# One indirect add of 4 KB pieces for each expert block, in place of two of 2 KB, in a Trainium2 encoder layer

## The chip, the cores and the metric

The kernel runs on all 8 cores of one Trainium2 chip. Each core has two of the sixteen sequences and works alone: nothing is exchanged between cores. The metric is the device time of the slowest core in microseconds, as the median of several runs. The profile is of one further execution, taken on its slowest core (core 3).

## The reference, cut to what matters

One encoder layer on x of 16 x 2048 x 1024 in float32. A mixing half (dilated attention, a gated convolution and cross-attention, merged by gates and projected) gives a new x. The second half is a mixture of experts: each token goes to two of 32 experts, and what they give is added to x.

```python
x = x + merged @ w_out
h2 = rmsnorm(x, g_ffn)
...
def expert_block(args):
    tok, wt, ex = args
    xb = hf[tok]
    y = (silu(xb @ w_gate[ex]) * (xb @ w_up[ex])) @ w_down[ex]
    return y * wt[:, None]
...
out = zeros((n, d)).at[row_tok].add(ys.reshape(n_rows, d))
```

## The kernel before, in words

A core handles 4096 tokens. For each of its two sequences it runs five stages with barriers between them: norm, attention, memory attention with convolution, merge, and output projection. The last one (`outproj`) works on tiles of 128 tokens: TensorE multiplies, VectorE adds the residual into `x1t` (L1173), and the SyncE queue stores x1t to the output (L1521), the normed rows `h2b` to a DRAM scratch `h2s` (L1513), and loads the next `xres` (L1509). The output is two DRAM tensors, out0 and out1, which hold the two halves of the 1024 columns as rows of 512 float32 (2 KB), so each tile is stored by two transfers. The host joins the halves. VectorE may overwrite an x1t buffer once both stores of two tiles earlier have landed.

After routing, the expert stage runs over 95 blocks of 128 rows, each with one expert. Five weight slots of 3 MB (`wall`), six buffers for gathered rows (`xg`), and four for results (`yt`) are in use. For a block b:

- GpSimd's queue issues, in this order, all indirect transfers: the gather of the rows of block b + 6 (`load_x`, L1439), the weights of block b + 5 (`load_w`, L1432), and the adds of block b into the output (`add_y`, L1447). The weights are really moved only where the slot's expert changes; elsewhere every row index is out of bounds, so the transfer is issued and moves no weights.
- TensorE transposes the rows (L637), does gate, transposes the activations (L659), does up and down (all through the helper line L386); ScalarE does silu (L894) and copies the first half of the result into yt, scaled by the row's weight (L906); VectorE multiplies (L1299) and copies the second half (L1305).
- Two blocks can hold the same token, and an add reads the output row and writes it back. So adds to the same bytes are put in a chain: the add of block b waits until that of block b - 1 has landed. There are two such chains, one for each half of the columns, each with its own semaphore and DRAM tensor; the half 0 add waits for ScalarE's copy and half 0's chain, the half 1 add for VectorE's copy and half 1's chain.
- A yt buffer is free again when the add of four blocks earlier has landed: ScalarE looks at chain 0, VectorE at chain 1.
- A weight slot is free when the down product of five blocks earlier is done.

The order of the queue is written out by hand:

```python
for b in range(NBLK):
    if b + NX < NBLK:
        load_x(b + NX, last_row)
    if b + NSLOT < NBLK:
        load_w(b + NSLOT, last_w)
    for h in range(2):
        add_y(b, h)
```

Of the kernel before, what the change touches and what calls it, by code (L numbers as in the profile page):

```python
# [5 lines left out]
F32 = mybir.dt.float32  # L6
BF16 = mybir.dt.bfloat16
I32 = mybir.dt.int32
ALU = mybir.AluOpType
# [4 lines left out]
SEQ = 2048  # L14
D = 1024
NSEQ = 2
NTOK = NSEQ * SEQ
NT = SEQ // 128
# [3 lines left out]
NBLK = 95  # L22
NSLOT = 5
NX = 6
NY = 4
# [73 lines left out]
def build_nc():  # L99
    nc = bass.Bass("TRN2", target_bir_lowering=False)  # L100
# [13 lines left out]
    W_OUT = din("w_out", [128, 8192])  # L114
    CST = din("consts", [128, 3930])
    W_EXP = din("w_exp", [NEXP, 128, WROW])
    OUT = [nc.dram_tensor("out%d" % h, [NTOK + 128, 512], F32, kind="ExternalOutput").ap() for h in range(2)]
    H2S = nc.dram_tensor("h2s", [NTOK, D], BF16, kind="Internal").ap()
    WST = nc.dram_tensor("wst", [NEXP * 128, WROW], BF16, kind="Internal").ap()

# [109 lines left out]
    x1t = [ar.alloc("x1t%d" % i, [128, D], F32) for i in range(2)]  # L230
# [36 lines left out]
    yt = [ar.alloc("yt%d" % i, [128, D], F32) for i in range(NY)]  # L267
# [8 lines left out]
    rowi = ar.alloc("rowi", [128, NBLK], I32)  # L276
# [18 lines left out]
    sem = nc.alloc_semaphore  # L295
# [42 lines left out]
    s_om2, s_x1, s_x1s = sem("out_projected"), sem("x1_added"), [sem("x1_stored%d" % i) for i in range(2)]  # L338
# [12 lines left out]
    s_gmm, s_umm, s_sil, s_mul = sem("gate_mm"), sem("up_mm"), sem("silu_done"), sem("act_written")  # L351
    s_atr, s_ae = sem("act_transposed"), sem("actT_written")
    s_ymm, s_yA, s_yD = sem("y_mm"), sem("y_by_act"), sem("y_by_dve")
    s_add = [sem("y_added%d" % h) for h in range(2)]

    NSTAGE = 5

# [347 lines left out]
    def scalar_program(e):  # L705
# [183 lines left out]
        def experts():  # L889
            def silu(b):  # L890
                e.wait_ge(s_gmm, b + 1)
                if b >= 2:
                    e.wait_ge(s_mul, b - 1)
                e.activation(out=sa[b % 2][:], in_=PF[0][:], func=AF.Silu).then_inc(s_sil, 1)  # L894

            def actT_write(b):
                e.wait_ge(s_atr, b + 1)
                if b >= 2:
                    e.wait_ge(s_ymm, 2 * (b - 1))
                e.activation(out=actT[b % 2][:], in_=PB[1][:, 0:4, :], func=AF.Copy).then_inc(s_ae, 1)  # L900

            def y_copy(b):
                e.wait_ge(s_ymm, 2 * b + 1)
                if b >= NY:
                    e.wait_ge(s_add[0], 16 * (b - NY + 1))
                e.activation(out=yt[b % NY][:, 0:512], in_=PF[2][:], func=AF.Copy, scale=roww[:, b:b + 1]).then_inc(s_yA, 1)  # L906

            e.wait_ge(s_rowi, 1)
            for b in range(NBLK + 1):
                if b < NBLK:  # L910
                    silu(b)
                if b >= 1:
                    actT_write(b - 1)
                    y_copy(b - 1)
# [24 lines left out]
    def vector_program(e):  # L939
# [210 lines left out]
        def outproj(b):  # L1150
            def h2T_copy(gt):
                for hf in range(2):
                    e.wait_ge(s_f2t, 2 * gt + hf + 1)
                    if gt >= 2:
                        e.wait_ge(s_lgm, gt - 1)
                    e.tensor_copy(out=h2T[gt % 2][:, hf * 4:(hf + 1) * 4, :],
                                  in_=PF[4 + hf][:].rearrange("p (k q) -> p k q", k=4)).then_inc(s_f2c, 1)

            def logits(gt):
                e.wait_ge(s_lgm, gt + 1)  # L1160
                e.tensor_tensor(out=lgA[:, gt, :], in0=PBF[gt % 2][:, 0:36], in1=biasB[:], op=ALU.add).then_inc(s_lg, 1)

            for t in range(NT + 2):
                gt = b * NT + t
                if t < NT:
                    sq = stat[:, 8 + gt % 2:9 + gt % 2]
                    e.wait_ge(s_xo[gt % 2], 16 * (gt // 2 + 1))
                    for h_ in range(2):
                        e.wait_ge(s_om2, 2 * gt + h_ + 1)
                        if gt >= 2:  # L1170
                            e.wait_ge(s_x1s[gt % 2], 32 * (gt // 2))
                        hs = slice(h_ * 512, (h_ + 1) * 512)
                        e.tensor_tensor(out=x1t[gt % 2][:, hs], in0=PF[(t % 2) * 2 + h_][:], in1=xres[gt % 2][:, hs], op=ALU.add).then_inc(s_x1, 1)  # L1173
                    e.wait_ge(s_frt, gt + 1)
                    e.reciprocal(out=sq, in_=sq).then_inc(s_frc, 1)
                    e.wait_ge(s_frc, gt + 1)
                    if gt >= 2:
                        e.wait_ge(s_h2b, gt - 1)
                    e.scalar_tensor_tensor(out=h2f[gt % 2][:], in0=x1t[gt % 2][:], scalar=sq, in1=gffnB[:], op0=ALU.mult,
                                           op1=ALU.mult).then_inc(s_h2, 1)  # L1180
                if 1 <= t <= NT:
                    h2T_copy(gt - 1)
                if t >= 2:
                    logits(gt - 2)
# [102 lines left out]
        def experts():  # L1287
            def xgT_write(b):
                e.wait_ge(s_xtr, b + 1)
                if b >= 2:  # L1290
                    e.wait_ge(s_umm, b - 1)
                e.tensor_copy(out=xgT[b % 2][:], in_=PB[0][:]).then_inc(s_xe, 1)

            def act_write(b):
                e.wait_ge(s_umm, b + 1)
                e.wait_ge(s_sil, b + 1)
                if b >= 2:
                    e.wait_ge(s_atr, b - 1)
                e.tensor_tensor(out=actb[b % 2][:], in0=PF[1][:], in1=sa[b % 2][:], op=ALU.mult).then_inc(s_mul, 1)  # L1299

            def y_copy(b):
                e.wait_ge(s_ymm, 2 * b + 2)
                if b >= NY:
                    e.wait_ge(s_add[1], 16 * (b - NY + 1))
                e.tensor_scalar(out=yt[b % NY][:, 512:1024], in0=PF[3][:], scalar1=roww[:, b:b + 1], scalar2=None, op0=ALU.mult).then_inc(s_yD, 1)  # L1305

            xgT_write(0)
            for b in range(NBLK + 1):
                if b < NBLK:
                    act_write(b)  # L1310
                if b + 1 < NBLK:
                    xgT_write(b + 1)
                if b >= 1:
                    y_copy(b - 1)
# [33 lines left out]
    def pool_program(e):  # L1348
# [91 lines left out]
                                 in_offset=bass.IndirectOffsetOnAxis(ap=rowi[:, b:b + 1], axis=0),  # L1440
                                 bounds_check=last_row, oob_is_err=False).then_inc(s_xg[b % NX], 16)

        def add_y(b, h):
            e.wait_ge(s_yA if h == 0 else s_yD, b + 1)
            if b >= 1:
                e.wait_ge(s_add[h], 16 * b)
            e.indirect_dma_start(out=OUT[h], out_offset=bass.IndirectOffsetOnAxis(ap=rowi[:, b:b + 1], axis=0),  # L1447
                                 in_=yt[b % NY][:, h * 512:(h + 1) * 512], in_offset=None, compute_op=ALU.add).then_inc(s_add[h], 16)

        def experts():  # L1450
            e.wait_ge(s_st, 16 * 6 * NEXP)
            last_row, last_w = e.to_reg(NTOK - 1), e.to_reg(NEXP * 128 - 1)
            e.wait_ge(s_widx, 1)
            for b in range(NSLOT - 1):
                load_w(b, last_w)
            e.wait_ge(s_xz, NX)
            e.wait_ge(s_rowi, 1)
            for b in range(NX):
                load_x(b, last_row)
            load_w(NSLOT - 1, last_w)  # L1460
            for b in range(NBLK):
                if b + NX < NBLK:
                    load_x(b + NX, last_row)
                if b + NSLOT < NBLK:
                    load_w(b + NSLOT, last_w)
                for h in range(2):
                    add_y(b, h)
            for h in range(2):
                e.wait_ge(s_add[h], 16 * NBLK)

        staged = [0]
        step(e.memset(identf[:], 0.0))
# [30 lines left out]
    def sync_program(e):  # L1503
        def outproj(b):
            def load_x(t):
                gt = b * NT + t
                if gt >= 2:
                    e.wait_ge(s_x1, 2 * (gt - 1))
                e.dma_start(out=xres[gt % 2][:], in_=X[b, t * 128:(t + 1) * 128, :]).then_inc(s_xo[gt % 2], 16)  # L1509

            def store_h2(gt):
                e.wait_ge(s_h2b, gt + 1)
                e.dma_start(out=H2S[gt * 128:(gt + 1) * 128, :], in_=h2b[gt % 2][:]).then_inc(s_h2s[gt % 2], 16)  # L1513

            for t in range(NT):
                gt = b * NT + t
                if t + 1 < NT:
                    load_x(t + 1)
                e.wait_ge(s_x1, 2 * gt + 2)
                for h_ in range(2):  # L1520
                    e.dma_start(out=OUT[h_][gt * 128:(gt + 1) * 128, :], in_=x1t[gt % 2][:, h_ * 512:(h_ + 1) * 512]).then_inc(s_x1s[gt % 2], 16)  # L1521
                if t >= 1:
                    store_h2(gt - 1)
            store_h2(b * NT + NT - 1)
            for q in range(2):
                e.wait_ge(s_x1s[q], 32 * (NT // 2) * (b + 1))
                e.wait_ge(s_h2s[q], 16 * (NT // 2) * (b + 1))

        e.dma_start(out=cst[:, 0:1024], in_=CST[:, 0:1024]).then_inc(s_gmx, 16)
# [108 lines left out]
```

## Time and profile before

| | us |
|---|---|
| median of 3 runs (lowest, highest) | 3013.59 (3012.09, 3017.66) |
| the profiled execution | 3018.16 |
| its span on the slowest core, first to last instruction | 3016.4 |
| spans of the eight cores | 2970.7 to 3016.4 |
| expert stage in it: first add issued, last add issued | 2157.55, 3005.23 |

Times inside the profile are microseconds from the start of the span. In the lists of instructions each line gives the start, the duration, the engine, the source line, the operation, and in square brackets how long the engine had been idle and what ended that. For an indirect transfer the duration is that of issuing it on GpSimd, not of moving the data. In the chain of waits a line that begins with DMA lasts from the issue of a transfer until it has landed.

### The profile page before, as it was taken

How to read it: one execution, taken by the hardware profiler on the slowest of the kernel's cores; microseconds unless marked ns; L12 is line 12 of the kernel's file. 1: busy time of each engine (PE TensorE's matmuls, PEld its weight loads, DVE VectorE, ACT ScalarE, POOL GpSimd, SP SyncE). 2: the span in 40 equal slices, each digit the busy share in tenths (PEclk: the TensorE clock that was granted, in tenths of full speed). 3: DMA queues.
4: the chain of work that ended last, by engine and by line, in shares of the span. 5: the costliest groups of instructions: out<-in, count | busy, mean ns of one | idle time of the engine just before them, and what ended most of it. 6: DMA issues, size and time to landing. Idle time of an engine off the chain costs nothing.

```text
span 3016.4 us, 41384 instructions; the slowest of 8 cores (2970.7 to 3016.4 us)
## 1 busy us (share of the span) xinstructions
PE 2318.9 (77%) x12564; PEld 1175.2 (39%) x12564; DVE 1354.7 (45%) x2828; ACT 986.3 (33%) x1929; POOL 684.8 (23%) x719
## 2 busy tenths in 40 slices
PE   2778788899987558777988999773766778667774
PEld 1345434344435424443433444452433334333332
DVE  5677645434434566664543444468421222122221
ACT  3656633422222346655343222230111122111211
POOL 0120000011000012001000100000355566555654
PEclk9788889999997778888999999886988889888887
DMA  6999748368537779986562581743688887988887
GB/s 160 108 112 120 102 66 98 49 85 116 71 55 195 173 140 117 111 107 98 76 87 44 92 116 20 162 153 123 206 201 209 201 208 130 240 194 201 163 196 123
DMA packets 117796, 394.35 MB, mean 131 GB/s; under 512 B 23622, under 2 KB 24646, under 8 KB 112848
## 3 DMA queue, kind: packets, MB, share of 16 engines
q0 software_dynamic: 93408, 328.82, 64.0%
q1 hardware_dynamic: 24176, 62.89, 6.8%
q8 instruction: 110, 1.80, 0.3%
q14 instruction: 102, 0.84, 0.1%
HBM read 659.26 MB, written 175.64 MB: 277 GB/s over the span
## 4 chain that ended last, share of the span: by engine, by line
PE 46%; DMA 23%; issue 11%; DVE 9%; ACT 6%; POOL 2%; POOLq 2%; DVEq 0%; ACTq 0%; SPq 0%
PE pf L386 32%; DMA out<-yt,rowi 17%; PE pb L386 7%; DMA wall<-wst,widx 2%; POOLq L371 2%; DMA xres<-x 2%; DVE s L987 2%; DMA xt<-x 1%; PE pf L628 1%; PE pf L447 1%; ACT qkT L723 1%; ACT qkT L725 1%; PE pf L468 1%; DVE ycv L1080 1%; PE pf L603 1%
## 5 line engine op out<-in xcount | busy, mean ns | idle before, releaser
L386 PE MATMUL pf<-wall,xgT 128*128 128x512 bf16 x1520 | 413.2, 421 | 227.7 <-DMA wall<-wst,widx 224.7
L1447 POOL DMA_INDIRECT out<-yt,rowi x190 | 303.9, 1599 | 311.8 <-DMA out<-yt,rowi 264.7
L386 PE MATMUL pf<-hT,wmg 128*128 128x512 bf16 x1536 | 346.3, 382 | 5.2 <-DVEq L371 5.2
L1299 DVE TENSOR_TENSOR actb<-pf,sa 128x512 bf16<-128x512 f32 x95 | 65.7, 692 | 575.0 <-PE pf L386 569.2
L386 PEld LDWEIGHTS pf<-wall,xgT 128*128 128x128 bf16 x1520 | 153.5, 106 | 428.3 <-issue 315.4
L860 ACT ACTIVATE sg<-pf 128x512 f32<-128x512 f32 x192 | 114.7, 597 | 413.3 <-PE pf L386 404.6
L386 PE MATMUL pf<-hT,wcv 128*128 128x512 bf16 x960 | 230.2, 394 | 3.2 <-DVE memT L951 2.2
L386 PEld LDWEIGHTS pf<-hT,wmg 128*128 128x128 bf16 x1536 | 151.2, 99 | 190.2 <-issue 11.9
L386 PE MATMUL pf<-wqkv,hT 128*128 128x512 bf16 x768 | 205.8, 431 | 19.9 <-POOLq L371 18.6
L894 ACT ACTIVATE sa<-pf 128x512 f32<-128x512 f32 x95 | 56.8, 598 | 458.4 <-PE pf L386 458.4
L386 PE MATMUL pf<-wall,actT 128*128 128x512 bf16 x760 | 179.5, 379 | 1.0 <-ACT actT L900 1.0
L1137 DVE TENSOR_TENSOR mtmp<-pf,sg 128x512 f32<-128x512 f32 x64 | 44.3, 692 | 265.1 <-PE pf L386 261.1
L1374 POOL DMA_DIRECT2D wcv<-w_cv x24 | 13.1, 559 | 624.6 <-PE pb L386 624.6
L1432 POOL DMA_INDIRECT wall<-wst,widx x95 | 100.3, 1056 | 218.9 <-DVE widx L1263 184.0
L1426 POOL DMA_DIRECT2D wst<-w_exp x192 | 100.1, 579 | 203.0 <-DVEq L371 203.0
L386 PEld LDWEIGHTS pf<-hT,wcv 128*128 128x128 bf16 x960 | 95.1, 101 | 117.4 <-issue 18.7
L386 PEld LDWEIGHTS pf<-wqkv,hT 128*128 128x128 bf16 x768 | 93.6, 125 | 114.2 <-issue 65.9
L906 ACT ACTIVATE yt<-pf,roww 128x512 f32<-128x512 f32 x95 | 65.4, 688 | 214.8 <-PE pf L386 176.8
L1378 POOL DMA_DIRECT2D wmg<-w_mg x48 | 26.0, 556 | 481.8 <-PE pf L386 359.9
L386 PE MATMUL pb<-wqkv,hT 128*128 128x256 bf16 (+1 forms) x848 | 128.1, 300 | 6.5 <-ACT qkT L725 6.5
L381 PE MATMUL pb<-ident,hb 128*128 128x128 bf16 x288 | 36.4, 306 | 121.7 <-DVE hb L947 121.7
L386 PE MATMUL pf<-wout,mT 128*128 128x512 bf16 x512 | 124.7, 401 | 5.4 <-DVEq L371 5.4
(232 smaller groups left out, 3846.0 us busy)
## 6 DMA issues: line engine op xcount, KB each, us to landing
wst<-w_exp POOLq DMA_DIRECT2D x192, 512.0 KB, 28.6
xt<-x SPq DMA_DIRECT2D x32, 512.0 KB, 5.2
xres<-x SPq DMA_DIRECT2D x32, 512.0 KB, 4.2
out<-x1t SPq DMA_DIRECT2D x64, 256.0 KB, 2.5
wmg<-w_mg POOLq DMA_DIRECT2D x32, 384.0 KB, 7.0
wqkv<-w_qkv POOLq DMA_DIRECT2D x18, 512.0 KB, 9.5
wcv<-w_cv POOLq DMA_DIRECT2D x24, 384.0 KB, 6.3
h2s<-h2b SPq DMA_DIRECT2D x32, 256.0 KB, 2.5
```

The costliest lines, as they stand in the source:

```text
L371: e.drain().then_inc(s_bar, 1)
L381: ins = e.transpose(out=PB[n % 2][:, k, :], in_=src[:, k * 128:(k + 1) * 128], identity=ident[:])
L386: ins = e.matmul(out, lhsT=lhs(k), rhs=rhs(k), start=k == 0, stop=k == nk - 1)
L860: e.activation(out=sg[j][:], in_=PF[j][:], func=AF.Sigmoid).then_inc(s_sg, 1)
L894: e.activation(out=sa[b % 2][:], in_=PF[0][:], func=AF.Silu).then_inc(s_sil, 1)
L906: e.activation(out=yt[b % NY][:, 0:512], in_=PF[2][:], func=AF.Copy, scale=roww[:, b:b + 1]).then_inc(s_yA, 1)
L987: e.tensor_reduce(out=s8[p][:], in_=sqb[p][:].rearrange("p (h d) -> p h d", h=8), axis=AX.X, op=ALU.add).then_inc(s_qss, 1)
L1137: e.tensor_tensor(out=mtmp[0][:], in0=PF[3][:], in1=sg[0][:], op=ALU.mult).then_inc(s_mg, 1)
L1299: e.tensor_tensor(out=actb[b % 2][:], in0=PF[1][:], in1=sa[b % 2][:], op=ALU.mult).then_inc(s_mul, 1)
L1426: e.dma_start(out=WST[ex * 128:(ex + 1) * 128, c], in_=W_EXP[ex, :, c]).then_inc(s_st, 16)
L1432: e.indirect_dma_start(out=wall[:, q * WROW:(q + 1) * WROW], out_offset=None, in_=WST, in_offset=bass.IndirectOffsetOnAxis(ap=widx[:, b:b ...
L1447: e.indirect_dma_start(out=OUT[h], out_offset=bass.IndirectOffsetOnAxis(ap=rowi[:, b:b + 1], axis=0), in_=yt[b % NY][:, h * 512:(h + 1) * ...
```

## The change

The output becomes one DRAM tensor with rows of 1024 float32 (4 KB). Each block is added by one indirect transfer of all 1024 columns, after both copies into yt, and in one chain. Both copies wait for that one chain when they reuse a yt buffer. The stores of x1t become one transfer per tile. The host no longer joins halves.

```diff
-    OUT = [nc.dram_tensor("out%d" % h, [NTOK + 128, 512], F32, kind="ExternalOutput").ap() for h in range(2)]
+    OUT = nc.dram_tensor("out", [NTOK + 128, D], F32, kind="ExternalOutput").ap()
...
-                    e.wait_ge(s_add[0], 16 * (b - NY + 1))
+                    e.wait_ge(s_add, 16 * (b - NY + 1))
...
-                            e.wait_ge(s_x1s[gt % 2], 32 * (gt // 2))
+                            e.wait_ge(s_x1s[gt % 2], 16 * (gt // 2))
...
-                    e.wait_ge(s_add[1], 16 * (b - NY + 1))
+                    e.wait_ge(s_add, 16 * (b - NY + 1))
...
-        def add_y(b, h):
-            e.wait_ge(s_yA if h == 0 else s_yD, b + 1)
+        def add_y(b):
+            e.wait_ge(s_yA, b + 1)
+            e.wait_ge(s_yD, b + 1)
             if b >= 1:
-                e.wait_ge(s_add[h], 16 * b)
-            e.indirect_dma_start(out=OUT[h], out_offset=bass.IndirectOffsetOnAxis(ap=rowi[:, b:b + 1], axis=0),
-                                 in_=yt[b % NY][:, h * 512:(h + 1) * 512], in_offset=None, compute_op=ALU.add).then_inc(s_add[h], 16)
+                e.wait_ge(s_add, 16 * b)
+            e.indirect_dma_start(out=OUT, out_offset=bass.IndirectOffsetOnAxis(ap=rowi[:, b:b + 1], axis=0),
+                                 in_=yt[b % NY][:], in_offset=None, compute_op=ALU.add).then_inc(s_add, 16)
...
-                for h in range(2):
-                    add_y(b, h)
-            for h in range(2):
-                e.wait_ge(s_add[h], 16 * NBLK)
+                add_y(b)
+            e.wait_ge(s_add, 16 * NBLK)
...
-                for h_ in range(2):
-                    e.dma_start(out=OUT[h_][gt * 128:(gt + 1) * 128, :], in_=x1t[gt % 2][:, h_ * 512:(h_ + 1) * 512]).then_inc(s_x1s[gt % 2], 16)
+                e.dma_start(out=OUT[gt * 128:(gt + 1) * 128, :], in_=x1t[gt % 2][:]).then_inc(s_x1s[gt % 2], 16)
```

## Rows read from the trace of the kernel before

**Rows 1.** The chain that ended last, whole span, by line.

```profile
PE pf L386 32%; DMA out<-yt,rowi 17%; PE pb L386 7%; DMA wall<-wst,widx 2%; POOLq L371 2%; DMA xres<-x 2%; DVE s L987 2%; DMA xt<-x 1%; PE pf L628 1%; PE pf L447 1%; ACT qkT L723 1%; ACT qkT L725 1%; PE pf L468 1%; DVE ycv L1080 1%; PE pf L603 1%
```

**Rows 2.** Stage, tail: length; PE, PEld, DVE, ACT, POOL busy; clock, DMA share, GB/s.

```profile
2157.50:2968.70 811.20, 586.20 (x3233) 282.62 (x3232) 183.76 (x270) 159.68 (x270) 466.87 (x352) 0.86 0.86 197
2968.70:3005.20 36.50, 19.66 (x108) 9.52 (x106) 6.27 (x9) 6.61 (x11) 21.36 (x14) 0.78 0.77 89
```

**Rows 3.** Waits in the expert stage: us, times, longest.

```profile
POOL out L1447 <- DMA out<-yt,rowi: 264.7, 54, 10.2
PE pf L386 <- DMA wall<-wst,widx: 224.7, 39, 11.0
```

**Rows 4.** GpSimd's instructions in order, a light step and a weight step.

```profile
2226.60 1.61 POOL L1447 DMA_INDIRECT out<-yt,rowi  x1 [0.27 <-issue]
2228.48 1.59 POOL L1447 DMA_INDIRECT out<-yt,rowi  x1 [0.27 <-PE pb L637]
2230.34 1.07 POOL L1439 DMA_INDIRECT xg<-h2s,rowi  x1 [0.27 <-issue]
2231.68 1.03 POOL L1432 DMA_INDIRECT wall<-wst,widx  x1 [0.27 <-DMA out<-yt,rowi]
2232.98 1.61 POOL L1447 DMA_INDIRECT out<-yt,rowi  x1 [0.27 <-issue]
...
2246.77 1.61 POOL L1447 DMA_INDIRECT out<-yt,rowi  x1 [7.00 <-DMA out<-yt,rowi]
```

**Rows 5.** TensorE in the same stretch: the down products, then the wait.

```profile
2228.00 1.89 PE L386 MATMUL pf<-wall,actT 128*128 128x512 bf16 x8
...
2233.85 1.89 PE L386 MATMUL pf<-wall,actT 128*128 128x512 bf16 x8
2244.91 0.59 PE L386 MATMUL pf<-wall,xgT 128*128 128x512 bf16 x1 [9.17 <-DMA wall<-wst,widx]
```

**Rows 6.** The chain of waits, same stretch and the tail: start, us, what.

```profile
2226.60 4.87 DMA out<-yt,rowi
...
2232.98 12.99 DMA out<-yt,rowi
...
2999.64 4.84 DMA out<-yt,rowi
```

**Rows 7.** GpSimd's adds: first weight step, end of the last one, the tail.

```profile
2164.11 1.61 POOL L1447 DMA_INDIRECT out<-yt,rowi  x1 [0.45 <-issue]
...
2177.41 1.61 POOL L1447 DMA_INDIRECT out<-yt,rowi  x1 [7.20 <-DMA out<-yt,rowi]
...
2968.71 1.62 POOL L1447 DMA_INDIRECT out<-yt,rowi  x1 [8.35 <-DMA out<-yt,rowi]
...
2996.70 1.55 POOL L1447 DMA_INDIRECT out<-yt,rowi  x1 [1.38 <-DMA out<-yt,rowi]
...
3002.34 1.55 POOL L1447 DMA_INDIRECT out<-yt,rowi  x1 [1.15 <-DMA out<-yt,rowi]
3005.23 1.55 POOL L1447 DMA_INDIRECT out<-yt,rowi  x1 [1.34 <-DMA out<-yt,rowi]
```

**Rows 8.** The DMA engines over 3005.2 to 3013.2, GB/s in slices of 0.2 us.

```profile
GB/s 92 102 205 205 215 154 10 0 0 0 92 72 0 0 0 20 123 205 195 236 184 154 31 0 0 0 0 0 0 0 0 0 0 0 0 0 0 0 0 0
```

**Rows 9.** The same over 2226.6 to 2234.6, a light step and a start of weights.

```profile
GB/s 328 338 348 226 124 21 0 0 0 0 31 133 61 20 61 82 164 246 195 143 164 103 92 31 41 82 82 133 205 297 144 143 164 184 584 440 297 297 266 164
```

**Rows 10.** DMA packets over 2234 to 2242, weights in flight.

```profile
DMA packets 138, 2.86 MB, mean 357 GB/s; under 512 B 15, under 2 KB 15, under 8 KB 23
```

**Rows 11.** SyncE's queue in the output projections: its wait for x1t.

```profile
SPq L1519 <- DVE x1t L1173: 138.6, 32, 18.3
```

**Rows 12.** DMA issues over the whole span: count, KB each, us to landing.

```profile
xres<-x SPq DMA_DIRECT2D x32, 512.0 KB, 4.2
out<-x1t SPq DMA_DIRECT2D x64, 256.0 KB, 2.5
```

**Rows 13.** ScalarE waiting for a yt buffer in the expert stage.

```profile
ACT yt L906 <- DMA out<-yt,rowi: 38.0, 17, 2.8
```

More of the change, by code:

```diff
@@ L353, in build_nc @@
     s_ymm, s_yA, s_yD = sem("y_mm"), sem("y_by_act"), sem("y_by_dve")
-    s_add = [sem("y_added%d" % h) for h in range(2)]
+    s_add = sem("y_added")
     NSTAGE = 5
@@ L1525, in outproj @@
             for q in range(2):
-                e.wait_ge(s_x1s[q], 32 * (NT // 2) * (b + 1))
+                e.wait_ge(s_x1s[q], 16 * (NT // 2) * (b + 1))
                 e.wait_ge(s_h2s[q], 16 * (NT // 2) * (b + 1))
@@ L1634 @@
     kernel.last = res
-    halves = [np.concatenate([np.asarray(r["out0"])[:NTOK], np.asarray(r["out1"])[:NTOK]], axis=1) for r in res.results]
-    out = np.concatenate([h.reshape(NSEQ, SEQ, D) for h in halves], axis=0)
+    out = np.concatenate([np.asarray(r["out"])[:NTOK].reshape(NSEQ, SEQ, D) for r in res.results], axis=0)
     return out.astype(np.float32)
```

## The prediction

> **What bounds the kernel now.** First the chain that ended last, by line [rows 1]. TensorE leads it over the whole span, but 17% of it, some 510 us, is the adds into the output, and adds exist only in the expert stage. Next the busy times of that stage [rows 2]: TensorE is busy 586 of 811 us, GpSimd 467, the DMA engines 86% with 197 GB/s. None is full. The waits say what is late [rows 3]: GpSimd's queue stood 265 us for an add to land, TensorE 225 us for weights.
>
> The two are one thing, and GpSimd's instructions in order show it [rows 4]. From the add at 2226.60 to the next block's at 2232.98 there are four issues without a pause: 1.61 + 1.59 + 1.07 + 1.03 and four gaps of 0.27, together 6.38 us. Down products follow each other in 5.85 us (2228.00 and 2233.85) [rows 5], and the add had landed after 4.87 us [rows 6]. So in such a **light step** the issues of GpSimd's queue are the bound, TensorE is quicker, and the chain has 0.7 us to spare. The next step is a **weight step**: the weights go out at 2231.68, the half 0 add behind them at 2232.98, and it lands only 12.99 us later [rows 6]; the queue goes on at 2246.77. TensorE stands from 2235.7 to 2244.91 for those weights [rows 5]: it had run three to four blocks ahead, as far as the yt buffers let it, so weights meant to come five blocks ahead are issued barely ahead. TensorE's wait is thus GpSimd's lateness, and the stage is the sum of the queue's steps.
>
> I took the distance between the half 0 adds of neighbouring blocks all through the stage (blocks 0 to 94, half 0 issued at 2157.55 and at 3002.34, 94 steps, 844.8 us). They are of four kinds. **38 light** steps, 6.39 us in the mean, 242.9 us. **31 weight** steps of 9.8 to 16.4 us, 431.4 us, 13.9 in the mean, the first from 2164.11 to 2177.41, the last ending at 2968.71 [rows 7]; 23 follow a step without weights and 8 follow another weight step. **19 others** of 6.6 to 8.5 us, 136.9 us, where an older half's landing or a y is waited for. **6 in the tail**, 5.6 us each, 33.6 us, such as 2996.70 to 3002.34 [rows 7]. There a half lands after 4.84 us [rows 6] and its successor goes out about 0.77 us later (5.64 - 4.84 = 0.80; by 2232.98 + 12.99 = 2245.97 and 2246.77 it is again 0.80). I take 0.77 as the **restart** after a landing.
>
> **What the change removes and adds.** One issue of 1.59 + 0.27 = 1.86 us goes from each block, so the queue could do a step in 4.5 us. But its price is in the chain: one transfer now carries 512 KB, and nothing of the next block's add can start until all of it has landed. The new light step is landing + 0.77, if that exceeds TensorE's 5.85.
>
> How long does 512 KB take to land? No row has such an add. The last add of the stage is alone, issued at 3005.23 [rows 8]. The slices show a first piece on each engine about 2.0 us after the issue began, a pause, and then the rest from 3.0 to 4.6 us; the four fullest slices of it move 205, 195, 236 and 184 GB/s, 205 in the mean. If the second 256 KB moves at that rate, it costs 262144 B / 205 GB/s = 1.28 us; with a little less for the fewer pieces I take **+1.25**, so a landing of 6.09 us. Lower bound: +0.2, the cost of a piece hardly growing with its size (not nothing, since twice the bytes must pass). Upper bound: +1.8, where the issue grows as well: it is 1.61 for an add against 1.07 for a gather of as many rows [rows 4], and another 0.54 may come with the second 2 KB. The middle value is taken because an add reads the old row besides the new one: weights move at 357 GB/s [rows 10], adds at 205, not far above half. That looks like a limit by bytes, which larger pieces don't lift.
>
> The sum at +1.25:
> - Light steps: 6.09 + 0.77 = 6.86 against 6.39, +0.47 x 38 = **+17.9 us**.
> - Weight steps after another step. Before, weight data start about 6.8 us after the preceding add (the jump to 584 GB/s in slice 35) [rows 9], 1.7 after their issue. After, the issue comes 1.86 us earlier (3.2 after the add), but the data queue behind the larger add, which ends some 0.25 before its landing, and behind 256 KB of gathered rows, some 0.9 us: 6.09 - 0.25 + 0.9 = 6.74. The early issue buys 0.06. Then the whole add follows the weights where only half 0 was waited for: +1.25. The pair costs +1.19, of which +0.47 is counted above: +0.72 x 23 = **+16.6 us**.
> - The 8 weight steps behind another: the engines have work throughout, the bytes are the same: 0.
> - The 19 others: 0. Waits for the older half go, the longer landing comes; at most 0.4 each either way, 8 us.
> - Tail: 6 x (6.86 - 5.6) = +7.5. The end comes one landing after the last block's add, 6.09, where it was 3005.23 + 4.84 - 3002.34 = 7.73: -1.6. Together **+5.9 us**.
>
> Together +40 us. At nothing I cost: the wait for both copies (y are ready three blocks ahead of their add; at the end the last y was there long before 3002.34; if that lead were gone, it is a VectorE copy of under 1 us a step); the later release of yt, for which ScalarE waits 38 us now [rows 13], hidden by the same lead; and the stores in the output projection. There 32 SyncE issues go, but that queue stands 139 us waiting for x1t [rows 11], and a store lands in 2.5 us, a 512 KB load in 4.2 [rows 12], of some 12 us until its buffer's next use. Behind a burst of other transfers it could be a few us either way.
>
> The trace's own time is 3018.2, 4.6 above the median of 3013.6; the 40 us go on the median: **3054 us**.
>
> Here a rule speaks the other way. By the Trainium skill, "DMA: Bandwidth & Descriptors", section on the anatomy of one DMA on the GpSimd path, a DMA takes about 2.0 us plus its bytes at 436 GB/s; by that, as an estimate, the second 256 KB would add 0.60 us, and the whole sum would come out near 3000. This case's trace doesn't agree for adds: 205 GB/s [rows 8] is less than half of that.
>
> **The rivals.**
> - *Bytes at the plain rate.* Adds of 4 KB reach the rate of weights, 357 GB/s [rows 10]: +0.73, landing 5.57, light step 6.34. Light -1.9; weight data start 0.58 earlier and land 0.73 later, +0.15 a pair, +4.6; tail +2.2; the 8 full steps move 512 KB of adds in 1.47 in place of 2.56 us, -8.8. Sum -4: 3010. For it: single slices above 230 GB/s [rows 8, 9]. Against: none lasts. The skill's figure above belongs to this mechanism.
> - *A piece costs much the same whatever its size*, so that halving the pieces nearly halves the adds. Price +0.4: landing 5.24, light step 6.01, -14.4; weight steps -3; tail 0; full steps -14. Sum -31: **2982**, faster. It decides from about +0.78 down, where the sum crosses zero. For it: the pause after each engine's first piece in rows 8 smells of round trips. Against: 2 KB pieces stream steadily at 184 to 236 GB/s behind it. The same page, in its rules for kernel authors, says to coalesce small transfers; here the pieces alone would gain.
> - *A dearer issue*, 1.61 growing to 2.15: landing 6.62, light step 7.39, +38; weight steps +17; tail +10. Sum +65: 3078. For it: an add's issue is already dearer than a gather's. Against: weights with rows of 24 KB are issued in 1.03 [rows 4], so the size of a row alone isn't it.
> - *The change doesn't do what it says*: each 4 KB row is still moved as two pieces of 2 KB. By bytes the result is the forecast's, near 3057.
>
> **How the numbers follow.** Forecast 0.52, plain rate 0.16, piece cost 0.16, dearer issue 0.10, still split 0.06. No change means within 0.2%, 6 us, about what a measurement of this kernel can tell. Faster: piece cost and a little of the plain rate, 0.18. Same: the rest of that, 0.14. Slower: 0.68. The forecast's own range (+1.0 to +1.4, with 8 us for the others) is 3035 to 3070. The range for 8 in 10 takes in the plain rate below and the dearer issue above: 3000 to 3085; the piece cost lies outside.
>
> **What would show it.** After, GpSimd's issues per block should be three, and light steps 6.9 us apart, each ended by an add's landing instead of by the issue; landings in the tail 6.1 us; the GB/s of a lone add still near 205; GpSimd's wait for adds clearly above 265 us; TensorE's busy time unchanged. It is wrong if light steps are 6.3 us or less, if the tail's landing is under 5.6, or if the packets over 2 KB don't fall in number. The output projection should last as long as before.

## The result and the profile after

| | before | after |
|---|---|---|
| median of the runs (lowest), us | 3012.84 (3008.74) | 3038.40 (3032.56) |
| ratio, with its 95% interval | | 1.0078 (1.0052 to 1.0103) |
| span of the profiled execution | 3016.4 (core 3) | 3039.3 (core 1) |

The change made the kernel 0.8% slower, some 24 us by the ratio and 25.6 between the medians. Executions in which one die shows a lower granted clock (3203.64 us of the changed kernel is one) take some per cent longer and are in no ratio here; where a run below has only two others, both are given, without an interval.

The page of the changed kernel has the adds as one group of 95 (name, busy and mean ns, idle before), and in its list of DMA issues the stores as 32 of 512 KB:

```profile
L1448 POOL DMA_INDIRECT out<-yt,rowi x95 | 152.6, 1606 | 485.9 <-DMA out<-yt,rowi 454.5
...
DMA packets 99506, 394.32 MB, mean 130 GB/s; under 512 B 21595, under 2 KB 22619, under 8 KB 94560
...
out<-x1t SPq DMA_DIRECT2D x32, 512.0 KB, 3.2
```

The issue costs 1.61 us as before [rows 4], so it didn't grow with the row. The bytes are the same with some 18000 packets fewer, so each row of 4 KB did go out in one piece. GpSimd waits 454.5 us for adds where it waited 265 [rows 3]. The stretch of the expert stage up to its last five steps, with the columns of [rows 2]:

```profile
2159.90:2989.80 829.90, 602.00 (x3272) 288.90 (x3271) 185.80 (x273) 161.16 (x273) 323.50 (x266) 0.85 0.77 193
```

GpSimd has less to do and the DMA engines are less busy (0.77 against 0.86) in a longer stretch. TensorE is busy 73% of the stretch at a granted clock of 0.85, where it was 72% at 0.86. So nothing became a busier resource; what grew is the time in which all of them stand. GpSimd's instructions show where, two light steps and a weight step:

```profile
2199.18 1.61 POOL L1448 DMA_INDIRECT out<-yt,rowi  x1 [6.36 <-DMA out<-yt,rowi]
2201.05 1.05 POOL L1439 DMA_INDIRECT xg<-h2s,rowi  x1 [0.27 <-issue]
2202.37 1.00 POOL L1432 DMA_INDIRECT wall<-wst,widx  x1 [0.27 <-issue]
2206.15 1.61 POOL L1448 DMA_INDIRECT out<-yt,rowi  x1 [2.78 <-DMA out<-yt,rowi]
...
2213.15 1.61 POOL L1448 DMA_INDIRECT out<-yt,rowi  x1 [2.81 <-DMA out<-yt,rowi]
...
2227.43 1.61 POOL L1448 DMA_INDIRECT out<-yt,rowi  x1 [10.10 <-DMA out<-yt,rowi]
```

Before, the same place had four issues back to back and pauses of 0.27 [rows 4]. Now the three issues end after 4.2 us and the queue stands 2.8 us for the landing: a light step of 7.0 us where it was 6.38. The chain of waits gives the landing itself, 6.2 us (4.87 for half 0 before [rows 6]), here and in the tail:

```profile
2199.18 6.18 DMA out<-yt,rowi
...
3019.15 6.23 DMA out<-yt,rowi
```

One core at a time says little here, since cores have different weights to load. From all eight cores' adds (first add of each block, to the next block's; a weight step is one of 9 us or more, a lighter step any shorter one; the last six steps, the tail, are apart) the means are:

| mean of 8 cores, us | before | after |
|---|---|---|
| first add of the stage, from the span's start | 2152.7 | 2145.1 |
| 94 steps in all | 829.8 | 863.9 |
| a weight step with the lighter step ahead of it, 21 such pairs | 20.94 | 20.58 |
| a weight step right behind another, 9 such | 11.8 | 11.9 |
| other lighter steps, 37 | 6.74 | 7.53 |
| a tail step | 5.90 | 7.38 |

The other lighter steps lost 29 us and the tail 9, and the pairs gave back 8 (0.36 x 21.2); what is left of the 34, some 4 us, is that the numbers of each kind shift a little. These are single executions. Two further profiles whose stage works as before (experiments 1 and 5) have 94 steps in 835 and 834 us, so the loss in the stage is 29 to 34 us. The stage began 7.6 us earlier; over all profiles of the study it begins at 2137 to 2150 us with whole stores and at 2144 to 2153 with half stores, so part of that is chance.

### The profile page after: what moved, and what is told of

The parts are those of the page before. It is cut to its first block, busy times and chain, and to the rows that moved or that the text cites. A ratio compares the mean times of both kernels' runs of the same rounds, so it can differ in the third digit from the quotient of the medians.

```text
span 3039.3 us, 41162 instructions; the slowest of 8 cores (2998.3 to 3039.3 us)
## 1 busy us (share of the span) xinstructions
PE 2316.7 (76%) x12564; PEld 1180.8 (39%) x12564; DVE 1353.8 (45%) x2828; ACT 983.5 (32%) x1929; POOL 527.9 (17%) x624
## 4 chain that ended last, share of the span: by engine, by line
PE 45%; DMA 27%; DVE 9%; issue 9%; ACT 6%; POOLq 2%; POOL 1%; DVEq 0%; ACTq 0%; SPq 0%
PE pf L386 32%; DMA out<-yt,rowi 21%; PE pb L386 7%; DMA wall<-wst,widx 2%; POOLq L371 2%; DMA xres<-x 2%; DVE s L987 2%; DMA xt<-x 1%; PE pf L628 1%; PE pf L447 1%; ACT qkT L723 1%; ACT qkT L725 1%; PE pf L468 1%; PE pf L603 1%; DVE ycv L1080 1%
## 5 line engine op out<-in xcount | busy, mean ns | idle before, releaser
L386 PE MATMUL pf<-wall,xgT 128*128 128x512 bf16 x1520 | 421.9, 428 | 230.4 <-DMA wall<-wst,widx 227.9
L1448 POOL DMA_INDIRECT out<-yt,rowi x95 | 152.6, 1606 | 485.9 <-DMA out<-yt,rowi 454.5
L386 PEld LDWEIGHTS pf<-hT,wmg 128*128 128x128 bf16 x1536 | 151.1, 98 | 190.3 <-issue 11.9
L386 PE MATMUL pf<-wqkv,hT 128*128 128x512 bf16 x768 | 189.1, 404 | 20.1 <-POOLq L371 18.8
L405 PE MATMUL pb<-ident,qkb 128*128 128x128 bf16 x384 | 40.9, 237 | 124.3 <-ACT qkT L725 102.0
```

The costliest lines, as they stand in the source:

```text
L386: ins = e.matmul(out, lhsT=lhs(k), rhs=rhs(k), start=k == 0, stop=k == nk - 1)
L405: ins = e.transpose(out=PB[n % 2][:, j, :], in_=qf[:, j * 128:(j + 1) * 128], identity=ident[:])
L1448: e.indirect_dma_start(out=OUT, out_offset=bass.IndirectOffsetOnAxis(ap=rowi[:, b:b + 1], axis=0), in_=yt[b % NY][:], in_offset=None, comp ...
```

## The experiments

Ratios are to the kernel before, run on the same chip. Steps are means over the eight cores of the profiled execution, unless a row is shown.

**1. The storage side alone.** One tensor, whole stores, but half adds in two chains (rows of 512 floats at twice the index, plus h).

```diff
...
-                e.wait_ge(s_add, 16 * b)
-            e.indirect_dma_start(out=OUT, out_offset=bass.IndirectOffsetOnAxis(ap=rowi[:, b:b + 1], axis=0),
-                                 in_=yt[b % NY][:], in_offset=None, compute_op=ALU.add).then_inc(s_add, 16)
+                e.wait_ge(s_add[h], 16 * b)
+            e.indirect_dma_start(out=OUT.rearrange("n (h c) -> (n h) c", h=2), out_offset=bass.IndirectOffsetOnAxis(ap=rowh[h][:, b:b + 1], axis=0),
+                                 in_=yt[b % NY][:, h * 512:(h + 1) * 512], in_offset=None, compute_op=ALU.add).then_inc(s_add[h], 16)
...
```

> Takes only the storage side of the change: one output tensor with rows of 4 KB, one store of 512 KB per tile, but the adds stay two halves of 2 KB in two chains. Theory (the cost is the single chain in the expert stage): within 0.2% of before, ratio 0.998 to 1.002, light steps still 6.4 us, set by four issues. Rival (layout or stores matter): ratio 1.005 or more, or 0.997 or less, and the first add of the stage at another time than in the kernel before.

Measured: 0.9970 (0.9952 to 0.9989). Lighter steps, here and below all steps under 9 us outside the tail, are 6.79 us (6.75 before). So none of the loss comes from the storage, and it brings a little, 9 us by the ratio. By VectorE's first and last addition into x1t, in the mean of all eight cores, the first output projection lasts 118.3 us here and 118.6 in the changed kernel, against 122.6 before; over all profiles of the study it is 116.1 to 119.2 in eight with whole stores and 121.8 to 123.5 in five with half stores, without overlap. I had costed this part at nothing. This kernel was the only one here that is clearly faster than the kernel before and gives the whole result.

**2. The single chain alone.** The kernel before, pieces of 2 KB, both halves in one chain.

```diff
...
-            e.wait_ge(s_yA if h == 0 else s_yD, b + 1)
+            e.wait_ge(s_yA, b + 1)
+            e.wait_ge(s_yD, b + 1)
             if b >= 1:
-                e.wait_ge(s_add[h], 16 * b)
+                e.wait_ge(s_add[0], 16 * b)
+                e.wait_ge(s_add[1], 16 * b)
...
```

> The kernel before with both halves of 2 KB put into one chain: both wait for both copies and for both halves of the block before. Theory (serial landing is the price, pieces matter little): slower than before by at least as much as the change, since the second half is issued 1.88 us behind the first and lands about 6.8 us after the first was issued; light steps 7.4 to 7.8 us, ratio 1.012 to 1.025. Rival (the 4 KB piece itself is what costs): ratio below 1.005, with light steps near 6.4.

Measured: 1.0327 (1.0284 to 1.0370), lighter steps 8.25 us, the stage 931 us. More than I expected, and in the expected direction: two 2 KB adds together take 7.94 us alone (experiment 5), where 7.4 to 7.8 was expected. The single chain costs 101 us of stage by itself; the 4 KB pieces with one issue fewer then give 67 of them back (931 to 864). So the larger piece is not the culprit; it is what softened the chain.

**3. The chain's depth, with 4 KB adds.** Odd blocks go to a scratch tensor, whose start from zero and whose sum with the output are left out.

```diff
...
-            if b >= 1:
-                e.wait_ge(s_add, 16 * b)
-            e.indirect_dma_start(out=OUT, out_offset=bass.IndirectOffsetOnAxis(ap=rowi[:, b:b + 1], axis=0),
-                                 in_=yt[b % NY][:], in_offset=None, compute_op=ALU.add).then_inc(s_add, 16)
+            if b >= 2:
+                e.wait_ge(s_add[b % 2], 16 * (b // 2))
+            e.indirect_dma_start(out=OUT if b % 2 == 0 else OUT2, out_offset=bass.IndirectOffsetOnAxis(ap=rowi[:, b:b + 1], axis=0),
+                                 in_=yt[b % NY][:], in_offset=None, compute_op=ALU.add).then_inc(s_add[b % 2], 16)
...
```

> The changed kernel, but blocks of odd number are added to a second scratch tensor in a chain of their own, so an add waits for that of two blocks earlier; the sum of the two tensors is left out, as is the start of the second from zero. Theory (waiting for the landing is the price, bytes and pieces are not): light steps fall from about 7.5 us to TensorE's 5.9, weight steps lose their pause too; ratio to before 0.96 to 0.985, GpSimd's wait for adds falls by more than half. Rival (the DMA engines' throughput is the bound with 4 KB adds): ratio 1.00 or more, since the same bytes move.

Measured: 0.9457 (0.9424 to 0.9491), better than the theory's range. GpSimd's instructions, light steps:

```profile
2211.14 1.61 POOL L1449 DMA_INDIRECT out<-yt,rowi  x1 [0.30 <-issue]
2213.06 1.04 POOL L1440 DMA_INDIRECT xg<-h2s,rowi  x1 [0.31 <-issue]
2214.41 0.99 POOL L1433 DMA_INDIRECT wall<-wst,widx  x1 [0.31 <-DMA out<-yt,rowi]
2215.70 1.61 POOL L1449 DMA_INDIRECT out<-yt,rowi  x1 [0.30 <-issue]
```

Three issues without a pause, 4.56 us a step, quicker even than TensorE's 5.85: here the adds go out without waiting for a y, so GpSimd catches up with results that lie ready. With the same transfers, the stage is 680 us, 184 less than in the changed kernel. The same stretch by busy time, columns as in [rows 2]:

```profile
2160.00:2840.00 680.00, 571.65 (x3220) 284.54 (x3278) 186.90 (x275) 162.50 (x275) 324.45 (x266) 0.92 0.98 237
```

The DMA engines are now busy 98% with 237 GB/s, against 77% and 193 in the changed kernel. That is the plain sign that waiting for one's own landing, not throughput, bounded the stage.

**4. The same depth with 2 KB pieces** (each half's chain split by odd and even blocks; the join is again left out).

> The kernel before with each half's chain split again by odd and even blocks, the odd ones into scratch tensors (their sum with the output is left out). Same pieces of 2 KB and same four issues a block as before, but no add waits for the block just before. Theory (waiting for landings is what two chains of 4 KB removed, and the fewer issues did the rest): light steps stay at 6.4 us, set by the four issues, and weight steps shorten to 12 to 12.5; ratio to before 0.97 to 0.99, clearly above the 0.946 of two chains of 4 KB. Rival (the depth of the chain does it all, issues are free): 0.94 to 0.955.

Measured: no interval; two runs of 2931.93 and 2895.59 us beside a median of 3014.7 of the kernel before on that chip, that is 0.960 to 0.973. The mean stage is 716 us: 36 more than with 4 KB pieces, lighter steps 6.85 against 4.92. By the stage, depth accounts for 113 us and the wide piece with its saved issue for 36 more. The rival that issues are free falls with the lighter steps; a finer split isn't settled.

**5. The transfers by themselves.** The kernel before, and behind it on each core lone transfers of 128 rows from yt to scratch tensors, each waited for: 1, 2, 4 KB adds, two of 2 KB together, then plain writes of 2, 4, and two of 2 KB. The whole row of them runs three times.

> The kernel before, followed by lone indirect transfers of 128 rows into scratch tensors, each waited for: adds of 1, 2 and 4 KB rows, a pair of 2 KB adds, plain writes of 2 and 4 KB rows, a pair of plain 2 KB. Theory (adds are limited by bytes, old row read besides the new one): add of 2 KB rows lands in 4.85 us, of 4 KB rows in 6.1 to 6.3, of 1 KB rows in 4.2; plain 4 KB lands 0.7 us after plain 2 KB, half the step of the adds; issue 1.55 for an add whatever its row, 1.0 for a plain one. Rival (a piece costs the same whatever its size): the three adds land within 0.5 us of each other. The pair of 2 KB adds should land 6.7 to 7.0 us after its first issue, later than the one of 4 KB.

GpSimd's instructions, second round, in that order (a start to the next start is a landing and a restart):

```profile
3050.16 1.61 POOL L1482 DMA_INDIRECT scr<-yt,rowi  x1 [3.32 <-issue]
3054.73 1.56 POOL L1482 DMA_INDIRECT scr<-yt,rowi  x1 [2.97 <-DMA scr<-yt,rowi]
3060.49 1.55 POOL L1482 DMA_INDIRECT scr<-yt,rowi  x1 [4.20 <-DMA scr<-yt,rowi]
3067.41 1.55 POOL L1482 DMA_INDIRECT scr<-yt,rowi  x1 [5.37 <-DMA scr<-yt,rowi]
3069.23 1.55 POOL L1482 DMA_INDIRECT scr<-yt,rowi  x1 [0.27 <-issue]
3075.48 0.99 POOL L1482 DMA_INDIRECT scr<-yt,rowi  x1 [4.69 <-DMA scr<-yt,rowi]
3078.97 0.97 POOL L1482 DMA_INDIRECT scr<-yt,rowi  x1 [2.50 <-DMA scr<-yt,rowi]
3083.03 0.96 POOL L1482 DMA_INDIRECT scr<-yt,rowi  x1 [3.10 <-DMA scr<-yt,rowi]
```

Distances in this round: 1 KB add 4.57, 2 KB add 5.76, 4 KB add 6.92, the pair of 2 KB adds 8.07; plain 2 KB 3.49, plain 4 KB 4.06. One core is not enough here. Over the eight cores and three rounds, 24 of each:

| us, start to next start | mean | lowest to highest |
|---|---|---|
| 1 KB add | 4.60 | 4.48 to 4.83 |
| 2 KB add | 5.59 | 5.39 to 5.78 |
| 4 KB add | 7.02 | 6.74 to 7.45 |
| pair of 2 KB adds | 7.94 | 7.62 to 8.23 |
| plain 2 KB | 3.51 | 3.46 to 3.67 |
| plain 4 KB | 4.08 | 4.03 to 4.29 |

So the second 2 KB of a row cost 1.43 us (1.25 forecast), two and a half times the 0.57 of a plain write, and one add of 4 KB beats two of 2 KB by 0.92. The issue is 1.55 to 1.61 for an add of any row. The rival of a flat price per piece falls. But the theory of bytes alone isn't clean either: from 1 to 2 KB, half the bytes, cost 0.99, where half of 1.43 would be 0.72.

**6. No reloads of weights**, in both kernels; later blocks then compute with stale weights.

```diff
...
-            step(e.tensor_tensor(out=isnew[:, NSLOT:], in0=blk[:, NSLOT:], in1=blk[:, 0:NBLK - NSLOT], op=ALU.not_equal))
+            step(e.memset(isnew[:, NSLOT:], 0.0))
...
```

> The kernel before without reloads of weights: only the first five slots are filled, later weight transfers are issued but move nothing (the later blocks compute with stale weights). All steps are then light. Theory: steps of 6.4 us set by the four issues of GpSimd, the stage 94 x 6.4 = 600 us, 240 us less than before: ratio about 0.92.

> The changed kernel without reloads of weights, as in the run beside it. Theory (landing of 6.2 plus restart of 0.77 sets every step): steps of 7.0 us, stage 660 us, so 55 to 60 us slower than the kernel before without reloads, more than the 25 us lost with reloads, because weight steps give some back. Rival (light steps of the changed kernel, 7.5 us in the mean, are long only through weights nearby): also 7.0, and then the difference 7.5 to 7.0 belongs to weights. Rival (contention of adds alone): 7.5 here too, stage 705 us.

Measured: 0.9269 (0.9208 to 0.9330) and 0.9433 (0.9372 to 0.9494). Steps outside the tail are 6.55 and 7.06 us, the stages 609.7 and 662.7. The chain of waits in the changed kernel without reloads:

```profile
2494.45 6.52 DMA out<-yt,rowi
...
2501.76 6.43 DMA out<-yt,rowi
...
2508.98 6.38 DMA out<-yt,rowi
```

The 7.06 is what a lone 4 KB add takes with its restart (7.02, experiment 5). Light steps alone thus cost the change 53 us; with weights it loses only 34 of stage. What makes 7.06 into 7.53 there is weights traffic, and the weight steps give time back. Most of it isn't the core's own traffic: in the changed kernel the 69 lighter steps that lie four or more behind the core's last weight step, and not just ahead of the next, still take 7.38 (7.51 in 70 such steps of the control of experiment 7). That leaves the weights of the other cores, which were not taken away by themselves. Busy time by windows inside the two stages (before, then after, without reloads):

```profile
2200.00:2740.00 540.00, 498.84 (x3002) 247.22 (x3000) 170.17 (x250) 147.29 (x250) 434.18 (x327) 1.00 0.74 107
```

```profile
2200.00:2800.00 600.00, 514.58 (x3066) 252.55 (x3064) 174.30 (x256) 152.25 (x258) 304.63 (x250) 0.99 0.56 98
```

Per block the engines are busy 0.74 x 6.55 = 4.8 us before and 0.56 x 7.06 = 4.0 after, for the same bytes: the 4 KB pieces do save the engines work, and it is not what the stage waits for.

**7. Filling the pause.** The changed kernel with weights in two transfers, gate and up ahead of the add, down behind it, and as a control both ahead.

```diff
...
-                    load_w(b + NSLOT, last_w)
+                    load_w(b + NSLOT, last_w, 0)
                 add_y(b)
+                if b + NSLOT < NBLK:
+                    load_w(b + NSLOT, last_w, 1)
...
```

> The changed kernel with each block's weights in two transfers: gate and up (2 MB) ahead of the add as now, down (1 MB) issued behind the add. Theory (after each landing the DMA engines idle for the restart and the issue, 0.77 + 2.0 us, which 1 MB of weights can fill): each of some 31 weight steps loses 1 to 2 us; ratio to before 0.985 to 1.000. Rival (the engines are full in weight steps): no gain over the changed kernel, ratio 1.007 or more.

> The same two transfers of weights, both ahead of the add, as a control for the split itself. Theory: as the changed kernel, ratio 1.005 to 1.013; GpSimd's issues of 5.9 us a block still fit into a step of 7.0.

> The changed kernel with the down weights issued behind the add, once more, for an interval. Theory: stage about 37 us shorter than in the changed kernel (mean over the cores 827 against 864), so a ratio to the kernel before of 0.990 to 1.001.

The first of these gave two runs and no interval (3001.00 and 2994.83 us beside a median of 3010.1 of the kernel before on that chip), the repeat 0.9989 (0.9957 to 1.0021); the control 1.0119 (1.0054 to 1.0185). GpSimd's instructions in the repeat (`wst` is gate and up, `wsd` down):

```profile
2216.05 0.99 POOL L1437 DMA_INDIRECT wall<-wst,widx  x1 [0.27 <-issue]
2222.60 1.61 POOL L1453 DMA_INDIRECT out<-yt,rowi  x1 [5.56 <-DMA out<-yt,rowi]
2224.48 1.03 POOL L1437 DMA_INDIRECT wall<-wsd,widx  x1 [0.27 <-issue]
```

The pairs with a weight step fall from 20.51 us in the control to 18.57, 1.9 each, while the other lighter steps stay at 7.5 to 7.7. So the change's loss can be made up by moving work into the pause that the landing leaves, and the kernel is then level with the one before, not better.

**8. Two chains made whole.** Experiment 3 with the scratch tensor set to zero by SyncE in the first merge stage, and added into the output at the end.

```diff
...
+            for t in range(8):
+                e.dma_start(out=OUT[t * 512:(t + 1) * 512, :], in_=OUT2[t * 512:(t + 1) * 512, :], accum_op=ALU.add, max_dma_last_dim=8192).then_inc(s_join, 16)
+            e.wait_ge(s_join, 16 * 8)
...
```

> Two chains of 4 KB made whole: the scratch tensor is set to zero by SyncE's queue during the first merge stage, and added into the output at the end by eight transfers of 2 MB from DRAM to DRAM. The stage as in the run without the join (0.946); the join moves 16.8 MB at the 205 GB/s of adds, 82 us, and nothing hides it: ratio 0.965 to 0.98. Rival (DRAM to DRAM adds run at half of that, since both operands are read from DRAM): 160 us, ratio 0.995 to 1.005. Setting to zero is hidden under TensorE's merge stage: at most 5 us.

Measured: no interval; two runs of 3046.52 and 3018.56 us beside a median of 3014.7 of the kernel before on that chip, that is 1.001 to 1.011. The window of the join:

```profile
2890.00:3040.00 150.00, 0.00 (x0) 0.00 (x0) 0.00 (x0) 0.00 (x0) 7.37 (x8) 0.50 0.98 112
```

An add from DRAM to DRAM runs at 112 GB/s with the engines full, so 16.8 MB take 150 us, all that the deeper chain had won. The theory's 82 us was wrong, the rival's 160 right.

## Why the prediction was right, and where its sum was not

- *The mechanism*: right. Three issues a block, light steps ended by the landing and no longer by the issue, a longer wait of GpSimd for adds, no resource fuller. Experiments 2, 3 and 6 carry it: the chain alone costs 101 us, and without it the stage falls by 184. The terms of the sum did worse.
- *The price of the second 256 KB*, +1.25: too small. It is 1.43 alone (experiment 5), 183 GB/s and not the 205 of the fullest slices. By the Trainium skill, "DMA: Bandwidth & Descriptors", section on the anatomy of one DMA on the GpSimd path, it would be 0.60; lone plain writes agree with that (0.57), lone adds don't, and the measurement decides. "A limit by bytes, which larger pieces don't lift" is half right: the landing grew nearly as bytes would have it, but the engines' busy time per block fell from 4.8 to 4.0 us (experiment 6), and where they are full, with deep chains, larger pieces and the saved issue gave 36 us (experiment 4).
- *Light steps*, +17.9 us, and *the 19 others*, 0: too small. 6.86 was forecast; it is 7.06 without weights, for the dearer landing, and 7.53 in the real mix, for other traffic. Outside the pairs with a weight step the forecast has 15 light steps at +0.47, some 7 us in all; the measured loss is 29. The steps forecast to stay don't: before, 71 of 466 lighter steps took over 7.2 us, after, 310 of 460.
- *Weight steps*: this term failed, its sign too. A pair was to cost 1.19 more and costs 0.36 less. For each transfer the trace has the times of its 16 signals, the last of which is its landing. Means over the pairs whose signals are complete, cores 0 to 3 (the others' records in the kernel before are not):

  | us from the first add of the lighter step | before (74 pairs) | changed (79) | one chain, experiment 2 (88) |
  |---|---|---|---|
  | weights issued | 5.30 | 3.26 | 5.14 |
  | that block's add landed whole (half 1) | 7.95 | 6.81 | 7.48 |
  | gathered rows ahead of the weights landed | 9.04 | 7.85 | 8.70 |
  | weights landed | 18.78 | 17.19 | 15.84 |
  | half 0 of the next add landed | 20.16 | | 18.20 |
  | next add landed whole | 21.41 | 19.85 | 19.94 |
  | end of the pair | 21.00 | 20.64 | 20.81 |

  The "+1.25: the whole add follows the weights where only half 0 was waited for" holds: before, half 1 landed 1.25 behind half 0, and the next add lands 2.66 behind the weights where half 0 landed 1.38 behind them. The step that failed is "the early issue buys 0.06": the weights land 1.6 us earlier. The forecast took the jump of the total rate at 6.8 us [rows 9] as the start of the weights. But half 1 of the add ahead, issued 1.88 behind half 0, landed only at 7.95, and the one whole add lands at 6.81, 1.1 us sooner; so does what is queued behind it. The other 0.4 is time of the weights themselves and stays open. Experiment 2 has an equal pair for another reason: it waits for half 1 as well, 1.7 us more, but its weights land 2.9 us sooner, which isn't explained either.
- *Back-to-back weight steps*, 0: right, 11.8 and 11.9. *Tail*, +7.5 for its steps: +8.9; the end behind the last block's first add, -1.6: -0.9. *Dearer issue* and *still split*: excluded by the issue of 1.61 and the number of packets.
- *Stores*, at nothing: they bring some 4 us in the first output projection and perhaps 1 in the second (experiment 1). The cover named, a store landing in 2.5 us, is the median: in that projection the slowest store of each core took 24.5 to 28.3 us before and 21.1 to 23.3 after. That this is what shortens the stage was not shown.
- *The sum*: +40 forecast, +24 measured. The stage alone gave 29 to 34. By the grouping above the lighter steps outside the pairs came out some 22 us above their forecast and the pairs some 35 below (27 forecast, -8 measured), and the storage side took 9. The total was nearer than its terms; that it fell inside the range owes something to luck.

## What to carry to other kernels

Where transfers must wait for each other's landing, count the chain's period (issue, data, landing, restart) before the bytes: two short chains that overlap can beat one wide transfer that moves the same bytes with less engine time. The wide piece is worth having where the chain is deep enough; here depth with wide pieces took 5.4% off (without the join), and the wide piece in a chain of depth one added 0.8%. If a chain can't be deepened, put independent transfers behind the waiting one, where its pause can hold them.

## What was not expected of the hardware

- An indirect add of 128 rows costs 4.60, 5.59 and 7.02 us for rows of 1, 2 and 4 KB, landing and restart included; plain writes of 2 and 4 KB cost 3.51 and 4.08 (experiment 5).
- An add from DRAM to DRAM in pieces of 8 KB runs at 112 GB/s, about half of the 205 in the fullest slices of an add from SBUF [rows 8].
- Behind 3 MB of weights the 16 signals of one add come in over 1.9 us, in lighter steps over 0.7 (half 0 in the kernel before, cores 0 to 3): the engines finish the same transfer far apart.
- A chained add of 4 KB rows takes 7.06 us a step without weights traffic, and 7.38 with it even where the core itself moves none.
- Storing tiles of 128 tokens in one transfer of 4 KB rows in place of two of 2 KB shortened the first output projection by 4 us.
